# Sparse attention over pairs of heads on halves of the TensorE array, values summed turned in PSUM, no turning stage

**Trace summary.** One profiled execution on the slowest core, in us unless ns is written; L12 is line 12 of the kernel. 1 busy time (PEld: TensorE's weight loads), 2 busy tenths in 40 slices (PEclk: granted clock), 3 DMA queues, 4 the chain that ended last, 5 costly groups with the idle time before them and its releaser, 6 DMA issues. The chain is left out here.

```text
span 2353.3 us, 27555 instructions
## 1 busy us (share of the span) xinstructions
PE 2077.0 (88%) x10580; PEld 1389.9 (59%) x10580; DVE 1424.2 (61%) x2525; ACT 610.0 (26%) x1010; POOL 462.4 (20%) x402
## 2 busy tenths in 40 slices
PE   7889998988987777777789888999999978899998
PEld 6679896864532222222257765666666866566584
DVE  5455555549788887555573575433657576433384
ACT  1411104322111111000010332333652061333372
POOL 1032002013443433334312001000101042100000
PEclk9889999999999999999998799999999999899999
DMA  5820664639999999999858002999995532598997
GB/s 209 304 109 1 216 215 148 250 143 391 414 421 422 422 421 421 422 421 419 358 191 244 11 1 75 370 354 356 382 379 218 212 108 74 223 365 351 353 391 279
DMA packets 142431, 650.97 MB, mean 277 GB/s; under 512 B 17975, under 2 KB 22735, under 8 KB 97083
## 3 DMA queue, kind: packets, MB, share of 16 engines
q1 hardware_dynamic: 94012, 354.09, 39.8%
q0 software_dynamic: 46336, 291.93, 30.4%
q10 hardware_dynamic: 1952, 3.18, 0.4%
HBM read 642.46 MB, written 16.85 MB: 280 GB/s over the span
## 5 line engine op out<-in xcount | busy, mean ns | idle before, releaser
L1842 PE MATMUL psum<-peer_uv_rows,peer_weight_diagonal 128*128 128x512 f32 x932 | 453.6, 615 | 109.1 <-DVE peer_weight_diagonal L1968 108.9
L1842 PEld LDWEIGHTS psum<-peer_uv_rows,peer_weight_diagonal 128*128 128x128 f32 x932 | 161.7, 190 | 391.6 <-DVE peer_weight_diagonal L1968 266.3
L1975 DVE SCALAR_TENSOR_TENSOR peer_uv_rows<-peer_uv_rows,peer_x 128x1024 f32<-128x1024 f32 x233 | 285.6, 1226 | 143.9 <-DMA peer_uv_rows<-peer_uv,peer_index 141.6
L1796 POOL DMA_INDIRECT peer_uv_rows<-peer_uv,peer_index x233 | 241.3, 1036 | 448.8 <-PE psum L1842 333.8
L147 DVE TENSOR_TENSOR moe_weight_parts<-weight_ring,moe_weight_parts 128x2048 fp32r<-128x2048 f32 x80 | 182.6, 2291 | 160.3 <-ACT moe_weight_parts L2867 159.7
L1875 ACT ACTIVATE peer_gelu<-peer_dots 128x1 f32<-128x1 f32 x256 | 51.5, 202 | 551.5 <-DVE peer_uv_rows L1975 499.9
L2867 ACT ACTIVATE moe_weight_parts<-weight_ring 128x2048 fp32r<-128x2048 f32 x80 | 152.1, 1911 | 40.4 <-DMA weight_ring<-moe_w 25.8
L153 PE MATMUL psum<-moe_weight_parts,moe_block_x_parts 128*128 128x512 f32 x352 | 143.9, 409 | 13.8 <-DVE moe_weight_parts L147 7.6
L154 PE MATMUL psum<-moe_weight_parts,moe_block_x_parts 128*128 128x512 f32 x352 | 140.5, 399 | 0.0
L155 PE MATMUL psum<-moe_weight_parts,moe_block_x_parts 128*128 128x512 f32 x352 | 140.5, 399 | 0.0
L2986 POOL DMA_INDIRECT h_t<-moe_tokens,moe_block_tokens x30 | 35.9, 1198 | 503.0 <-PE psum L2685 413.2
(11 more groups left out here) (565 smaller groups left out, 3932.3 us busy)
## 6 DMA issues: line engine op xcount, KB each, us to landing
weight_ring<-moe_w SPq DMA_DIRECT2D x76, 2048.0 KB, 9.8
weight_ring<-ada_w SPq DMA_DIRECT2D x24, 2048.0 KB, 9.4
moe_weight_ring_end<-moe_w SPq DMA_DIRECT2D x20, 2048.0 KB, 12.7
weight_ring<-w_in SPq DMA_DIRECT2D x17, 2048.0 KB, 9.5
weight_ring<-hgrn_w_in SPq DMA_DIRECT2D x8, 2048.0 KB, 9.4
moe_results<-moe_block_out POOLq DMA_DIRECT2D x26, 512.0 KB, 9.6
weight_ring<-nsa_w_in SPq DMA_DIRECT2D x5, 2048.0 KB, 9.2
weight_ring<-peer_wq SPq DMA_DIRECT2D x4, 2048.0 KB, 8.1
```

Of the source, the lines that this page charges most:

```text
L1796: nc.gpsimd.indirect_dma_start(buffer(t), None, S.dram["peer_uv"], bass.IndirectOffsetOnAxis(ap=experts[:, t:t + 1], axis=0)).then_inc(row ...
L1842: last = nc.tensor.matmul(S.ps[:, 2 * a + c, :], diag[:, t % 4, :], v_rows(t)[:, c * BANK:(c + 1) * BANK], start=(i == 0), stop=(i == PICK ...
L1975: nc.vector.scalar_tensor_tensor(u_rows(t), u_rows(t), 1.0, x2[:, t // PICKS, :], ALU.mult, ALU.mult, accum_out=dots[:, t:t + 1]).then_inc ...
```

**Starting point.**

- time, median (range) of 3: 2351.73 us (2351.6 to 2354.89)
- the profiled execution: 2355.11 us, span 2353.3 us
- PE, DVE, ACT, POOL busy, whole span: 2077.0, 1424.2, 610.0, 462.4 us

**Task.**

```python
q = rms_norm(q.reshape(b, t, G, R, Dh), q_gain)
kc = rms_norm(compress_blocks(kc, cmp_pe[0], cmp_w1[0], cmp_w2[0]), k_gain[0])
vc = compress_blocks(vc, cmp_pe[1], cmp_w1[1], cmp_w2[1])
ks, kw = rms_norm(ks, k_gain[1]), rms_norm(kw, k_gain[2])
gates = sigmoid(gl).reshape(b, t, G, R, 3)
...
p_c = masked_softmax(q_b @ kc * scale + bias, dist_c >= 0);   o_c = p_c @ vc
p_s = masked_softmax(q_b @ k_sel * scale + bias, dist_s >= 0); o_s = p_s @ v_sel
p_w = masked_softmax(q_b @ k_w * scale + bias, mask_w);        o_w = p_w @ v_w
o = gate_b[..., 0:1] * o_c + gate_b[..., 1:2] * o_s + gate_b[..., 2:3] * o_w
...
return o @ w_out
```

**Change tried.** Queries of two heads are turned together into 128 partitions, and keys are written twice, to partitions 0 to 63 and 64 to 127, so that the score products of two heads use one half of the array's rows each; no zeroed partitions are needed. Each head's probabilities are scaled by gate over sum on GpSimd before they are turned. The value products have the values as the stationary side and give the output turned, 64 features by 128 tokens; the compressed, selected and window branches of a head are summed in PSUM, two heads on the two halves of the columns. ScalarE copies the odd head's turned probabilities, VectorE the even head's. ScalarE stores the result over the pair's queries, `qT`, which the output projection reads; the separate compressed values, the gathering by VectorE and the turning stage are gone.

```diff
-        for h in range(0, QH, 4):
-            turns.append((qT, (h,), h * DH))
+        for h in range(0, QH, 8):
+            turns.append((qT, (h // 2,), h * DH))
...
-        jobs = [(a, t) for t in [6, 7, 0, 1, 2, 3, 4, 5] for a in range(NT)]
+        jobs = [(a, t) for t in [4, 5, 0, 1, 2, 3] for a in range(NT)]
...
+                def twice(out, src):
+
+                    for r in range(2):
+                        last = nc.tensor.matmul(out[DH * r:DH * r + DH, :], src, ident, start=True, stop=True)
+                    return last
...
+                        if dst is qT:
+                            last = nc.tensor.transpose(S.ps[:, i % 6, j * P:(j + 1) * P], x[:, a, c + j * P:c + (j + 1) * P], ident)
+                            continue
+                        src = x[:, a, c + j * DH:c + (j + 1) * DH]
+                        if dst is kT:
+                            last = twice(S.ps[:, i % 6, j * P:(j + 1) * P], src)
+                        else:
+                            last = nc.tensor.transpose(S.ps[0:DH, i % 6, j * P:(j + 1) * P], src, ident)
...
-        prob = S.hT[:, 0:4, :].rearrange("p (s b) t -> p s b t", s=2)
-        pt = S.hT[:, 4:8, :].rearrange("p (s x) (y t) -> p s (x y) t", s=2, y=2)
+        prob = S.hT[:, :, :].rearrange("p (s b) t -> p s b t", s=4)
+        pt = st.sb("probs_t", [P, 4, 4, P])
...
+        PAIRS = NT * QH // 2
+        place = lambda p: divmod(p, QH // 2)
...
+        side = lambda r: slice(DH * r, DH * r + DH)
+        score_bank = lambda i: i % 4
...
+                for i in range(2 * PAIRS):
+                    a, k = place(i // 2)
+                    pool.wait_ge(weighted, i + 1)
+                    for b in range(2):
+                        part = prob[:, i % 4, b, 0:keys(a)]
+                        nc.gpsimd.tensor_scalar(part, part, sm[:, i, b:b + 1], None, ALU.mult).then_inc(scaled, 1)
...
+                def exponent(i):
+
+                    a, k = place(i // 2)
                     act.wait_ge(maxed, 2 * i + 2)
+                    if i >= 4:
+                        act.wait_ge(turned, i - 3)
                     for b in range(2):
...
+                        act.activation(prob[:, i % 4, b, 0:keys(a)], S.ps[:, score_bank(i), b * T:b * T + keys(a)], ACT.Exp,
                                        bias=mx[:, i, b:b + 1], scale=-1.0, accum_out=sm[:, i, b:b + 1]).then_inc(exped, 1)
+
+                def store(p):
+
+                    a, k = place(p)
+                    act.wait_ge(valued, p + 1)
+                    act.activation(qT[:, k, a * P:(a + 1) * P][:, ::-1], S.ps[:, 6 + p % 2, 0:P], ACT.Copy).then_inc(stored, 1)
+                exponent(0)
+                exponent(1)
+                for p in range(PAIRS):
+                    if p + 1 < PAIRS:
+                        exponent(2 * p + 2)
+                        exponent(2 * p + 3)
+                    act.wait_ge(turned, 2 * p + 2)
+                    if p >= 2:
+                        act.wait_ge(valued, p - 1)
+                    n = 2 * (place(p)[0] + 1)
+                    act.activation(pt[:, (2 * p + 1) % 4, 0:n, :].rearrange("p j t -> p (j t)"), S.ps[:, 5, 0:n * P], ACT.Copy).then_inc(copied_odd, 1)
+                    if p:
+                        store(p - 1)
+                store(PAIRS - 1)
...
+                    nc.vector.tensor_tensor(pc[:, a, :, 0:NC], pc[:, a, :, 0:NC], cc[:, a, :].rearrange("p (h o) -> p h o", o=1).to_broadcast([P, QH, NC]),
+                                            ALU.mult).then_inc(c_scaled, 1)
...
+                def weigh(i):
+
+                    a, h = divmod(i, QH)
+                    dve.wait_ge(exped, 2 * i + 2)
+                    link(nc.vector.reciprocal(sm[:, i, :], sm[:, i, :]))
+                    nc.vector.tensor_tensor(sm[:, i, :], sm[:, i, :], gates[:, a, h, 1:3], ALU.mult).then_inc(weighted, 1)
                 dve.wait_ge(zeroed, 1)
...
+                c_shift(0)
+                c_shift(1)
+                pair_max(0)
+                c_scale(0)
+                weigh(0)
+                weigh(1)
+                pair_max(1)
+                c_scale(1)
+                c_copy(0)
+                c_copy(1)
+                for p in range(PAIRS):
+                    if p + 1 < PAIRS:
+                        weigh(2 * p + 2)
+                    dve.wait_ge(turned, 2 * p + 1)
+                    if p >= 2:
+                        dve.wait_ge(valued, p - 1)
+                    n = 2 * (place(p)[0] + 1)
+                    nc.vector.tensor_copy(pt[:, 2 * p % 4, 0:n, :].rearrange("p j t -> p (j t)"), S.ps[:, 4, 0:n * P]).then_inc(copied_even, 1)
+                    if p + 1 < PAIRS:
+                        weigh(2 * p + 3)
+                    if p + 2 < PAIRS:
+                        pair_max(p + 2)
...
+                    for j in range(QH // 2):
+                        for r in range(2):
+                            nc.tensor.matmul(S.ps[:, 2 * a + r, j * CPAD:(j + 1) * CPAD], qT[side(r), j, a * P:(a + 1) * P], kcT[side(r), j // 2, :],
+                                             start=(j == 0), stop=False)
...
+                def score(p):
+
+                    a, k = place(p)
+                    if p < 2:
+                        pe.wait_ge(c_shifted, p + 1)
+                    else:
+                        pe.wait_ge(exped, 4 * (p - 1))
                     for b in range(2):
...
+                        for r in range(2):
+                            last = nc.tensor.matmul(S.ps[:, score_bank(2 * p + r), b * T:b * T + keys(a)], qT[side(r), k, a * P:(a + 1) * P],
+                                                    kT[side(r), b, k // 2, 0:keys(a)], start=True, stop=True)
                     last.then_inc(scored, 1)
...
+                    pe.wait_ge(scaled, 2 * i + 2)
...
+                def values(p):
+
+                    a, k = place(p)
+                    g = k // 2
+                    out = [S.ps[side(r), 6 + p % 2, 0:P] for r in range(2)]
+                    if p == 0:
+                        pe.wait_ge(c_copied, NT)
+                    if p >= 2:
+                        pe.wait_ge(stored, p - 1)
+                    for r in range(2):
+                        nc.tensor.matmul(out[r], VC[:, g, (2 * k + r) % QR, :], pcT[:, a, g, :], start=True, stop=False)
+                    pe.wait_ge(copied_even, p + 1)
+                    pe.wait_ge(copied_odd, p + 1)
                     for b in range(2):
...
+                        c0 = (O_VS, O_VW)[b] + g * DH
                         for j in range(a + 1):
...
+                            for r in range(2):
+                                last = nc.tensor.matmul(out[r], x[:, j, c0:c0 + DH], pt[:, (2 * p + r) % 4, b * (a + 1) + j, :],
+                                                        start=False, stop=(b == 1 and j == a))
                     last.then_inc(valued, 1)
...
+                c_turn(0)
+                c_turn(1)
+                for p in range(PAIRS):
+                    turn(2 * p)
+                    turn(2 * p + 1)
+                    if p + 2 < PAIRS:
+                        score(p + 2)
+                    values(p)
...
-        transpose_model(S, x[:, :, 0:D], S.hT)
-    out_projection(S, S.gate)
...
+        out_projection(S, S.gate, qT)
```

More of the change, by code:

```diff
@@ L2069, in _ @@
                 link = linker(pool, zeroed)
-                for part in (compress[DH:P, :, :], compress[0:DH, 2 * KG:2 * KG + 2, :], w2[DH:P, 0], w2[0:DH, 1], w1[DH:P], hid[:, :, :, :], VC[:, :, :, :], qT[DH:P, :, :],
-                             kT[DH:P, :, :, :], kcT[DH:P, :, :]):
+                for part in (compress[DH:P, :, :], compress[0:DH, 2 * KG:2 * KG + 2, :], w2[DH:P, 0], w2[0:DH, 1], w1[DH:P], hid[:, :, :, :], VC[:, :, :, :]):
                     link(nc.gpsimd.memset(part, 0.0))
@@ L2084, in _ @@
                 work.scalar(act)
[L2085 removed]
+                act.wait_ge(zeroed, 7)
                 act.wait_ge(pe_read, 1)
@@ L2127, in _ @@
                 nc.vector.tensor_copy(pec[:, :], S.ps[:, 6, 2 * KG * NC:(2 * KG + 1) * NC + 1:NC]).then_inc(pe_read, 1)
-                for i in range(4, 10):
+                for i in range(4, 8):
                     move(i)
@@ L2136, in _ @@
                 nc.vector.tensor_tensor(kc[:, :], kc[:, :], gr[:, 1, :], ALU.mult).then_inc(kc_ready, 1)
-                for i in range(10, len(jobs)):
+                for i in range(8, len(jobs)):
                     move(i)
                 dve.wait_ge(kc_turned, 1)
-                link(nc.vector.tensor_copy(kcT[0:DH, :, :].rearrange("p g n -> p (g n)"), S.ps[0:DH, 7, 0:P]))
+                link(nc.vector.tensor_copy(kcT[:, :, :].rearrange("p g n -> p (g n)"), S.ps[:, 7, 0:P]))
             @block.tensor
@@ L2177, in _, with nsa_attention @@
                 last.then_inc(vc_made, 1)
-                for i in range(10, len(jobs)):
+                for i in range(8, len(jobs)):
                     turn(i)
-                    if i == 11:
```

(145 more changed lines are left out.)

25 lines of the change are left out of this document (9 added, 16 removed).

**Outcome.** The kernel now needs 1.5% less time.

The changed kernel took 2317.03 us (2313.25 to 2318.05) against 2351.66 us before: 34.6 us less, ratio 0.9853, interval 0.9839 to 0.9867. Its profiled execution took 2317.07 us with a span of 2315.3 us.

What follows compares the result with a forecast made beforehand. The prediction took the loop to be bounded by TensorE together with the chain from score to values. Loop -4 and -3 us, turning stage -4.5 and the rest -3 summed to -14.5 us: 2337 us, range 2324 to 2347 us.

Steps and rivals of the forecast that it cites:

- the loop: Loop of 16 head pairs: 4.7 us per pair with 256 keys, 3.4 with 128; -4 and -3 us.
- the turning stage: Between last addition and output projection: 5.05 us go, a boundary of about 0.5 us stays; -4.5 us, the firmest term.
- the rest: Preparation and compressed part: four fewer moves, compressed scores on half arrays, no separate compressed values; perhaps -3 us together.
- the loop is bounded by TensorE together with the chain: Loop: TensorE, busy most of it, and the chain score, maximum, exponential, turn, copy, values set its 5.23 and 3.76 us pairs.
- from 4 to 10 per pair: Loop, 256 keys: value products grow this much in number, but on half arrays, so they save little.
- Two halves at once: Score products: two heads' share the array, as 384 half-column records elsewhere did, 230 us of work in 117.7 us busy.
- GpSimd's scalings: Loop: four scalings of 256 elements added per pair, about 2.2 us, under the period.
- since other chains run beside them: Why the savings in preparation, compressed scores and compressed values were put at only perhaps -3 us together.
- The rival, 2368 us: Loop: unhidden weighing and scaling between exponential and turn add about 1.5 us per pair, 24 us in all; slower 0.07.

**Why the prediction was wrong: the direction held, the sizes were less than half.**

**What made the kernel 34.6 us faster.** The prediction was 2337 us, 14.5 us less, with a range from 2324 us; the kernel took 2317.03 us. The sparse-attention stage shrank by 33.3 us: the loop over pairs of heads by 15.9, the compressed scores by 7.5, the end with the turning stage by 5.6, the gap ahead of the loop by 2.6 and the preparation by 1.8. Two things did most of it. The first is VectorE's relief in the loop: in the kernel before, with its full-array products, copying the odd heads on ScalarE and cutting the gathering took the loop from 72.5 to 62.0 us by itself, 2340.13 us in all. The second is two products at once on halves of the array, which made TensorE cheaper both in the loop and in the compressed scores.

**Where the sum failed.** Predicted were -7 us for the loop, -4.5 for the turning stage and -3 for the rest; measured were -15.9, -5.6 and -11.8. Two terms failed by nearly the same amount, the loop by 8.9 us and the rest by 8.8.

**The loop, predicted -7 us, measured -15.9.** The failing step was "the loop is bounded by TensorE together with the chain", with VectorE's lighter load named but not priced. With 128 keys a pair fell from 3.76 to 2.85 us when VectorE was relieved with full-array products, and the changed kernel has 2.80: there the relief gave nearly all. With VectorE's old work put back into the changed kernel, a pair with 128 keys took 3.46 us. With 256 keys relief gave 5.23 to 4.66 us, where TensorE was busy 23.30 of 23.30 us; the rest, to 3.96 us, came with the cheaper products. The waits before had said it: ScalarE waited 32.5 us and TensorE 12.6 us for VectorE in the loop, while VectorE was itself busy 34.23 of 44.7 us with 256 keys.

**The halves in the loop.** The prediction let value products grow "from 4 to 10 per pair"; before, a pair with 256 keys had 4 per head, so 8. Ten on half the columns took some 1.3 us, not the 2 x 1.16 us of the full array, and scores 1.13 us instead of 2 x 1.03. TensorE's own time for a pair came down from 4.66 to 3.35 us; the latter showed when GpSimd's work was halved and TensorE was busy 13.40 of 13.40 us. The Trainium skill's page "TensorEngine Tiling (Array Packing)", section "Overview", gives up to twofold for a dimension of at most 64. The traces agree: 2.06 / 1.13 = 1.8 for the scores.

**Two halves at once: this part of the mechanism was right.** The prediction let two heads' products share the array. The row it read this from, 384 records of 600 ns in 117.7 us, overstated it, since single full-array records of 592 ns also start every 430 ns; but the sharing is real. In the changed kernel the score records start in couples, about 7 ns apart, and couple follows couple after 112 ns with 32 columns and 216 ns with 256, as single records do on the full array. Apart they are no cheaper: with the compressed scores issued in one group for each half, sixteen records long, the records started singly, 111 ns apart at full clock, save for four couples where the groups meet, and the stage took 11.8 instead of 7.4 us. The value block, in groups of eight, took 1.53 instead of 1.04 us. The 256-column scores took 1.14 us in either order, because in groups of four all their records still started in couples. A record doesn't say which half it used; that a couple is one record of each is read from these counts.

**GpSimd's scalings, predicted 2.2 us per pair, measured 4 x 0.92 = 3.7.** This term was mis-sized, and it hid a part of the gain. The prediction took half of a two-operand product of 512 columns. The scaling took 923 ns for 256 columns, and GpSimd became the loop's limit, busy 14.44 of 15.82 us. With half its work left out the kernel took 2309.01 us, 8.0 us less. So the slower order of the value products cost nothing: TensorE had idle time to fill, and was then busy 22.58 of 23.00 us.

**The rest outside the turning stage, predicted -3 us, measured -11.8.** The compressed scores were the mis-sized term; the prediction gave them no price of their own. Two windows of them, before and after (us; busy and instructions of TensorE, its weight loads, VectorE, ScalarE, GpSimd; granted clock, DMA share, GB/s):

```profile
1307.70:1322.60 14.90, 14.90 (x75) 14.90 (x75) 0.99 (x3) 2.76 (x4) 0.84 (x1) 0.52 0.01 1
```

```profile
1306.80:1314.20 7.40, 7.40 (x73) 6.75 (x72) 0.99 (x3) 2.67 (x4) 0.75 (x1) 0.72 0.01 3
```

TensorE and its weight loads were busy all 14.90 us, no other engine for more than 2.76, and the granted clock was 0.52. The prediction had taken a good part of this saving to be hidden, "since other chains run beside them". Here nothing hid it: what the products save, they save in full, and at half clock. Records on the full array started 111 ns apart at full clock and 213 ns at half. Issued in separate groups the half-row products took 11.8 us, 3.1 less; since single records started no closer, this goes by the trace to the couples where the groups meet and to the clock, which fell 3.1 us after the first of them, 0.7 us after it in the kernel before. Alternating gave the other 4.4 us with nearly the same clock, which fell 3.2 us after the first. In both kernels the clock fell to half, 1.2 GHz, in this stage, after a stretch in which TensorE had gaps (busy 8.69 of 12.0 us before, 7.43 of 10.0 after). No run separates the 2.6 us ahead of the loop and the 1.8 us of the preparation further.

**The turning stage, predicted -4.5 us.** The mechanism and nearly the size were right: 6.2 us from the last value product to the projection became 0.6. The stage put back into the changed kernel cost 3.5 us in the trace, as it then ran at full clock, turning for 1.94 us instead of 3.47. That leaves 2.1 of the 5.6 us. In the kernel before with VectorE relieved and the gathering cut, the stage also ran at full clock and the same stretch took 4.1 us: by subtraction 1.5 of the 2.1 us are the lower clock and some 0.6 the gathering behind the last values.

**The rival, 2368 us.** The longer chain from exponential through weighing and scaling to turning didn't cost 1.5 us per pair: TensorE waited 6.4 us for GpSimd in the whole loop, 0.4 per pair. That the work two pairs ahead hid the rest is likely, but no run leaves it out.

**What to carry to other kernels.**

Price each engine's load per round of a loop, not the busiest one's alone: an engine with idle time can hold the loop through its place in the chain, and the waits by releaser show it. When work moves to another engine, price it there by the same operation and shape, since the new engine can become the limit and hide what the others save. A stretch in which TensorE runs alone at half clock, as the compressed scores did, gives up all that its products save, so price it first. And before a change of order is read as keeping two things apart, look at the starts of the single records: here it did so only in groups longer than four.

**What the runs showed of the hardware.**

- GpSimd's multiplication by one value per partition took 441, 604 and 923 ns for 64, 128 and 256 columns of float32: 2.5 ns per further column. VectorE's copies of 256 and 512 columns took 422 and 689 ns, 1.0 ns per column. The Trainium skill's page "GPSIMD Engine Reference", section "Engine selection", puts GpSimd's one-operand work at roughly line rate; by these rows it is some 2.4 times slower per column, and the measurement decides.
- By their starts, records on the two halves of the array ran at the same time, and a single one on half the rows came no sooner after the last than one on the full array, 111 ns. At full clock 32 records of 32 columns on half the rows took 1.98 us alternating and 3.41 us in groups of sixteen (clock 0.97). In groups of four per half the order made no difference, 1.13 against 1.14 us; in groups of eight and sixteen just four couples formed.
- The clock fell inside the changed kernel's loop behind two waits of TensorE for GpSimd. The timeline of TensorE, and a window (the granted clock is the third number from the end):

```profile
1345.75 0.66 PE L2393 MATMUL psum<-constants,h_t 128*128 128x128 f32 x4 [0.38 <-POOL h_t L2238]
1347.55 1.11 PE L2393 MATMUL psum<-constants,h_t 128*128 128x128 f32 x4 [1.14 <-POOL h_t L2238]
1348.59 2.08 PE L2380 MATMUL psum<-nsa_k_t,nsa_q_t 64*128 64x256 f32 x8
```

```profile
1348.60:1350.60 2.00, 2.00 (x10) 1.18 (x9) 0.00 (x0) 0.77 (x2) 2.00 (x3) 0.50 0.00 0
```

The score block took 2.08 us instead of 1.13. With GpSimd's work halved every score block with 256 keys took 1.13 to 1.14 us. But the wait isn't shown to be the cause: with the value products in separate groups the same wait of 1.14 us, at 1349.63 us, was followed by a score block of 1.13 us. Of the changed kernel's loop some 8.4 us ran at half clock, at its start and here; of the loop before, none. No run prices that.
